# Opening of a two-block network kernel: x loaded whole ahead of the weights, angles on GpSimd, state-space steps moved

**Trace summary.** One profiled execution on the slowest core, in us unless ns is written; L12 is line 12 of the kernel. 1 busy time (PEld: TensorE's weight loads), 2 busy tenths in 40 slices (PEclk: granted clock), 3 DMA queues, 4 the chain that ended last, 5 costly groups with the idle time before them and its releaser, 6 DMA issues.

```text
span 1718.8 us, 28202 instructions
## 1 busy us (share of the span) xinstructions
PE 1333.8 (78%) x12496; PEld 927.3 (54%) x12496; DVE 576.7 (34%) x806; ACT 413.3 (24%) x506; POOL 134.7 (8%) x155
## 2 busy tenths in 40 slices
PE   7999889999899987566666665989986656656665
PEld 5688768997788853232332332778853223322232
DVE  7855775355578430000000001496430000000001
ACT  5236234443353321010101011443311000101011
POOL 0220300000024000000000000034000000000000
PEclk9999999999899989898898888999989897889887
DMA  9134243554343599999999999333699999999996
GB/s 324 50 123 147 111 166 120 176 207 156 138 147 123 207 406 426 426 428 425 428 426 426 427 425 411 135 136 123 254 398 425 424 428 424 428 425 427 426 425 290
DMA packets 86148, 516.38 MB, mean 300 GB/s; under 512 B 6336, under 2 KB 6464, under 8 KB 53056
## 3 DMA queue, kind: packets, MB, share of 16 engines
q1 hardware_dynamic: 82576, 509.20, 73.0%
q0 software_dynamic: 992, 3.42, 0.6%
q10 hardware_dynamic: 2512, 2.75, 0.5%
HBM read 514.30 MB, written 1.05 MB: 300 GB/s over the span
## 4 chain that ended last, share of the span: by engine, by line
DMA 47%; PE 38%; DVE 7%; ACT 3%; issue 3%; POOL 1%; SPq 1%; DVEq 0%; ACTq 0%; POOLq 0%
DMA ring<-in_w_down 24%; DMA ring<-in_w_gate 19%; PE dense L1457 8%; PE dense L1458 8%; PE dense L1459 8%; DMA ring<-in_w_up 2%; PE dense L1474 2%; PE bank L1935 2%; PE bank L1960 2%; ACT ring_parts L773 1%; DVE work L1292 1%; DMA ring<-in_w_in 1%; PE dense L1491 1%; DVE ring_parts L1122 1%; DVE work L1283 1%
## 5 line engine op out<-in xcount | busy, mean ns | idle before, releaser
L1935 PE MATMUL bank<-ring,work 128*32 128x256 f32 x2688 | 203.0, 456 | 146.9 <-DMA ring<-in_w_up 90.1
L1935 PEld LDWEIGHTS bank<-ring,work 128*32 128x32 f32 x2688 | 92.8, 127 | 252.5 <-DMA ring<-in_w_up 110.7
L1122 DVE TENSOR_TENSOR ring_parts<-ring,ring_parts 128x4096 fp32r<-128x4096 f32 (+1 forms) x44 | 184.7, 4207 | 109.3 <-ACT ring_parts L773 109.2
L1389 DVE TENSOR_TENSOR work<-work,bank 128x256 f32<-128x256 f32 x32 | 13.5, 422 | 569.7 <-ACT work L926 569.7
L926 ACT ACTIVATE work<-bank 128x256 f32<-128x256 f32 x32 | 12.3, 384 | 752.3 <-PE bank L1935 752.3
L773 ACT ACTIVATE ring_parts<-ring 128x4096 fp32r<-128x4096 f32 (+1 forms) x45 | 154.1, 3431 | 109.5 <-DMA ring<-in_w_in 50.7
L1935 PE MATMUL bank<-work 128*32 128x256 f32 x1408 | 108.0, 461 | 74.5 <-DMA work<-in_w_up 42.0
L1457 PE MATMUL dense<-xT_parts,ring_parts 128*128 128x256 f32 x448 | 130.4, 291 | 2.7 <-DVE ring_parts L1122 2.7
L1960 PE MATMUL bank<-ring,work 128*32 128x256 f32 x1344 | 86.7, 402 | 56.8 <-DMA ring<-in_w_down 49.7
L1459 PE MATMUL dense<-xT_parts,ring_parts 128*128 128x256 f32 x448 | 127.8, 285 | 0.0
L1935 PEld LDWEIGHTS bank<-work 128*32 128x32 f32 x1408 | 50.8, 127 | 128.2 <-DMA work<-in_w_up 53.1
(11 more groups left out here) (325 smaller groups left out, 2210.9 us busy)
## 6 DMA issues: line engine op xcount, KB each, us to landing
ring<-in_w_gate SPq DMA_DIRECT2D x42, 2048.0 KB, 40.9
ring<-in_w_up SPq DMA_DIRECT2D x42, 2048.0 KB, 40.9
ring<-in_w_down SPq DMA_DIRECT2D x42, 2048.0 KB, 40.9
work<-in_w_gate SPq DMA_DIRECT2D x22, 2048.0 KB, 40.6
work<-in_w_up SPq DMA_DIRECT2D x22, 2048.0 KB, 40.8
work<-in_w_down SPq DMA_DIRECT2D x22, 2048.0 KB, 40.7
ring<-in_w_in SPq DMA_DIRECT2D x18, 2048.0 KB, 8.4
ring<-in_even_w_in SPq DMA_DIRECT2D x10, 2048.0 KB, 9.9
```

The costliest lines, as they stand in the source:

```text
L1122: tt(lo, slot_of(u), hi.bitcast(F32), ALU.subtract).then_inc(lo_done, 1)
L1935: last = mm(WB[0][32 * q:32 * q + 32, 256 * (j % 2):256 * (j % 2) + 256], xeT[:, 4 * (j // 2) + k, :], w[:, k * D + 256 * q:k * D + 256 * ...
```

**Old kernel.**

| | us |
|---|---|
| median of three executions | 1721.05 |
| lowest, highest | 1720.64, 1723.84 |
| the profiled execution | 1720.64 |
| its span in the profile | 1718.8 |

**Computes.**

```python
def s5_ssm(u, ...):                                # u: (S, 32 groups, 16)
    lam = lax.complex(a_re, a_im)                  # 32 groups x 64 states
    dt = jnp.exp(log_dt)[:, None]
    lam_bar = jnp.exp(lam * dt)
    b_bar = ((lam_bar - 1.0) / lam)[..., None] * b_mat
    ...                                            # scan: state = lam_bar * state + b_bar u; y = C state + D u
                                                   # then gelu and a gated linear unit

def first_block(x, ...):
    for layer in range(2):
        h = rmsnorm(x, pre_norm[layer])
        y = even_mixer(h, ...) if layer == 0 else odd_mixer(h, ...)
        x = x + rmsnorm(y, post_norm[layer])
```

**Change tried.**

- x is loaded by one DMA instead of one for each half of the tokens, ahead of the vectors and the constants, and the sync queue waits for it before it issues any weight load.
- The pair masks and the router weights are loaded on ScalarE's queue as soon as x is there, instead of after the small tables of the state-space model; VectorE turns the masks into bytes earlier.
- The small vectors of the state-space model are computed after the norm of x, instead of before and between it.
- The eight transposes of the state-space input matrix come inside unit 0, ahead of its second quarter, instead of ahead of the unit.
- The angles of the cosines and sines are computed on GpSimd in four blocks, instead of on VectorE in one; so is the low part of x. ScalarE takes the four sines ahead of the copies of the transposed powers.
- VectorE takes `states(0)` ahead of the low part of unit 3 and of the blocks within a step, and the other states one place earlier too; the steps in `SSM_STEPS` have other places.

```diff
--- before.py
+++ after.py
@@ -125,8 +125,8 @@
 
 
 
-SSM_STEPS = {1: "U", 2: "G0 G1 G2 G3", 3: "G4 G5 G6 G7", 4: "V0 V1", 6: "T0 T1", 7: "T2 T3", 10: "V2", 11: "Y0", 12: "V3",
-             14: "Y1", 17: "Y2", 19: "Y3", 21: "R"}
+SSM_STEPS = {1: "U", 4: "G0 G1 G2 G3", 5: "G4 G5 G6 G7", 6: "V0 V1", 7: "T0 T1", 8: "T2 T3", 10: "V2", 11: "Y0", 12: "V3",
+             13: "Y1", 15: "Y2", 18: "Y3", 20: "R"}
 
 PAIR_STEPS = {0: "S0", 3: "T0 S1", 4: "O0", 5: "T1 S2", 6: "O1", 7: "T2 S3", 8: "O2", 9: "T3 S4", 10: "O3", 12: "T4 S5", 13: "O4",
               14: "T5 S6", 15: "O5", 16: "T6 S7", 17: "O6", 18: "T7", 19: "O7"}
@@ -421,8 +421,7 @@
         g_lo_done = sem("g_lo_done")
 
         small_in = sem("small_in")
-        x_in = [sem(f"x_in{i}") for i in range(NT)]
-        vec_in = sem("vec_in")
+        x_in = sem("x_in")
         bmat_in = sem("bmat_in")
         cmat_in = sem("cmat_in")
         pool_in = sem("pool_in")
@@ -531,11 +530,10 @@
 
         @block.sync
         def _(sp):
-            sp.dma_start(vec[:], a["vectors"]).then_inc(vec_in, 16)
-            for i in range(NT):
-                sp.dma_start(x[:, i, :], a["x"][0][i * P:(i + 1) * P, :]).then_inc(x_in[i], 16)
+            sp.dma_start(x[:], a["x"][0].rearrange("(i p) n -> p i n", p=P)).then_inc(x_in, 16)
+            sp.dma_start(vec[:], a["vectors"]).then_inc(small_in, 16)
             sp.dma_start(con[:], a["constants"]).then_inc(small_in, 16)
-
+            sp.wait_ge(x_in, 16)
             def load(u):
                 src, k, n = units[u]
                 if free_at(place[u]):
@@ -589,7 +587,7 @@
         def _(gp):
             own = Chain(gp, pool_own)
             g = nc.gpsimd
-            gp.wait_ge(x_in[0], 16)
+            gp.wait_ge(x_in, 16)
             gp.dma_start(b_rows, a["ssm_b"].rearrange("p (c f n) -> p c f n", c=4, f=2)).then_inc(bmat_in, 16)
             lo, hi = VEC["ssm_d"]
             for i in range(SL):
@@ -597,6 +595,22 @@
                              a["vectors"][:, lo:hi].rearrange("(j m) c -> m j c", j=4)).then_inc(skip_in, 16)
             gp.wait_ge(xt_ps, 4)
             gp.dma_start(cmat, a["ssm_c"].rearrange("p (f t m) -> p f t m", f=2, t=SSM_TILES)).then_inc(cmat_in, 16)
+
+            gp.wait_ge(x_hi_done, 1)
+            g.tensor_tensor(x0_lo, xT[:].rearrange("p c (i s) -> p c i s", i=NT),
+                            x0_hi.bitcast(F32).rearrange("p c (i s) -> p c i s", i=NT), ALU.subtract).then_inc(x_lo_done, 1)
+            gp.wait_ge(small_in, 32)
+            gp.wait_ge(phi_ready, 1)
+            for c in range(4):
+                angle = cs[:, :, 4 * SB * c:4 * SB * (c + 1)]
+                own.link(g.tensor_tensor(angle[:, 1, :].rearrange("p (t b) -> p t b", t=4),
+                                         cn("block_start").unsqueeze(1).to_broadcast([P, 4, SB]),
+                                         small[:, 0, 4 * c:4 * c + 4].unsqueeze(2).to_broadcast([P, 4, SB]), ALU.mult))
+                own.link(g.tensor_tensor(angle[:, 0, :], angle[:, 1, :], cn("quarter").to_broadcast([P, 4 * SB]), ALU.add))
+                own.link(g.tensor_tensor(whole, angle, cn("round").unsqueeze(1).to_broadcast([P, 2, 4 * SB]), ALU.add))
+                own.link(g.tensor_tensor(whole, whole, cn("unround").unsqueeze(1).to_broadcast([P, 2, 4 * SB]), ALU.add))
+                g.tensor_tensor(angle, angle, whole, ALU.subtract).then_inc(frac_ready, 1)
+                gp.wait_ge(frac_ready, c + 1)
 
             for w, t in enumerate((q_tok, k_tok)):
                 gp.wait_ge(dense_out, 3 + 2 * w)
@@ -666,6 +680,11 @@
         def _(act):
             own = Chain(act, act_own)
             s = nc.scalar
+            act.wait_ge(x_in, 16)
+            act.dma_start(raw_masks, a["pair_masks"]).then_inc(masks_in, 16)
+            for l in range(2):
+                act.dma_start(wr[:, l], a["w_router_2"][l].rearrange("(k p) e -> p k e", p=P)).then_inc(router_in, 16)
+
             def load_sqrt():
 
                 own.link(s.activation(warm[:], eps[:], ACT.Sqrt))
@@ -698,15 +717,16 @@
                 s.activation(dst[:, c0:c0 + 4, :], DP[u % 2 if d is None else d][:].rearrange("p b (c s) -> p (b c) s", c=2),
                              func).then_inc(dense_out, 1)
 
-            act.wait_ge(vec_in, 16)
+            act.wait_ge(eps_set, 1)
+            load_sqrt()
+            act.wait_ge(x_in, 16)
+            for i in range(NT):
+                rms(i, x[:, i, :])
+            act.wait_ge(small_in, 32)
+
             s.activation(small[:, 1, :], vc("log_dt"), ACT.Exp).then_inc(tiny, 1)
             act.wait_ge(tiny, 1)
             s.activation(small[:, 2, :], small[:, 1, :], ACT.Ln).then_inc(tiny, 1)
-            act.wait_ge(eps_set, 1)
-            load_sqrt()
-            for i in range(NT):
-                act.wait_ge(x_in[i], 16)
-                rms(i, x[:, i, :])
             act.wait_ge(tiny_v, 1)
             s.activation(small[:, 5, :], small[:, 4, :], ACT.Exp).then_inc(tiny, 1)
             act.wait_ge(tiny, 3)
@@ -715,19 +735,15 @@
             act.wait_ge(tiny_v, 2)
             s.activation(small[:, 8:10, :], small[:, 8:10, :], ACT.Sin, scale=TURN).then_inc(tiny, 1)
 
-            act.dma_start(raw_masks, a["pair_masks"]).then_inc(masks_in, 16)
-            for l in range(2):
-                act.dma_start(wr[:, l], a["w_router_2"][l].rearrange("(k p) e -> p k e", p=P)).then_inc(router_in, 16)
+            act.wait_ge(xT_ready, 4)
+            s.activation(x0_hi, xT[:], ACT.Copy).then_inc(x_hi_done, 1)
             for k in range(2):
                 act.wait_ge(bmat_ps, 1)
                 s.activation(bmat[:, 8 * k:8 * k + 8].rearrange("p t f m -> p (t f m)"), WB[k][:], ACT.Copy).then_inc(bmat_sb, 1)
 
-            act.wait_ge(xT_ready, 4)
-            s.activation(x0_hi, xT[:], ACT.Copy).then_inc(x_hi_done, 1)
-
             def sincos(c):
 
-                act.wait_ge(frac_ready, 2)
+                act.wait_ge(frac_ready, c + 1)
                 angle = cs[:, :, 4 * SB * c:4 * SB * (c + 1)]
                 s.activation(angle, angle, ACT.Sin, scale=TURN).then_inc(cs_ready, 1)
 
@@ -774,16 +790,16 @@
 
             act.wait_ge(unit_done, 1)
             s.activation(u_steps, DP[0][:].rearrange("p z (c b i) -> p (z c) i b", c=2, i=SL), ACT.Copy).then_inc(dense_out, 1)
+            act.wait_ge(masks_set, 1)
             for j in range(4):
                 blocks_in(j)
             high_part(3)
+            for c in range(4):
+                sincos(c)
             for k in range(SSM_TILES // 2):
                 bpow_transposed(k)
-            act.wait_ge(masks_set, 1)
             tok_out(1, q_tok, 0, HD ** -0.5)
             high_part(4)
-            for c in range(4):
-                sincos(c)
             tok_out(2, q_tok, 512, HD ** -0.5)
             gelu(0)
             high_part(5)
@@ -985,10 +1001,15 @@
                     normalise(i)
                     gain_out(i, name, x_lo if k == 1 else x_lo2)
 
+            for i in range(NT):
+                normalise(i)
+            dve.wait_ge(small_in, 32)
+            for i in range(NT):
+                gain_out(i, "pre0")
+
             def sm(n):
                 return small[:, n, :]
 
-            dve.wait_ge(vec_in, 16)
             dve.wait_ge(tiny, 2)
             own.link(tt(sm(3), vc("log_dt"), sm(2), ALU.subtract))
             own.link(stt(sm(3), sm(3), 1.0, sm(1), ALU.add, ALU.mult))
@@ -1011,14 +1032,12 @@
             own.link(tt(sm(8), sm(8), sm(10), ALU.subtract))
             tt(sm(9), sm(0), sm(11), ALU.subtract).then_inc(tiny_v, 1)
 
-            for i in range(NT):
-                normalise(i)
-            for i in range(NT):
-                gain_out(i, "pre0")
-
             dve.wait_ge(tiny, 4)
             own.link(tt(sm(6), sm(4), sm(6), ALU.subtract))
             own.link(stt(sm(5), sm(6), 1.0, sm(5), ALU.add, ALU.mult))
+
+            dve.wait_ge(masks_in, 16)
+            v.tensor_copy(masks[:].rearrange("p l n -> p (l n)"), raw_masks).then_inc(masks_set, 1)
 
             own.go(tt(sm(1), sm(5), sm(5), ALU.mult))
             dve.wait_ge(tiny, 5)
@@ -1041,8 +1060,6 @@
                 own.go(tt(z[:, 0], by_re[:, 0], by_im[:, 1], ALU.subtract))
                 own.link(tt(z[:, 1], by_re[:, 1], by_im[:, 0], ALU.add))
             v.memset(stat[:, 7, 0:1], 0.0).then_inc(bpow_ready, 1)
-            dve.wait_ge(masks_in, 16)
-            v.tensor_copy(masks[:].rearrange("p l n -> p (l n)"), raw_masks).then_inc(masks_set, 1)
 
             own.go(ts(sm(1), sm(3), -1.0, None, ALU.add))
             own.go(tt(sm(10), vc("a_re"), vc("a_re"), ALU.mult))
@@ -1068,19 +1085,6 @@
                 own.go(tt(z[:, 0], by_re[:, 0], by_im[:, 1], ALU.add))
                 own.link(tt(z[:, 1], by_re[:, 1], by_im[:, 0], ALU.subtract))
             v.memset(stat[:, 7, 0:1], 0.0).then_inc(cpow_ready, 1)
-            turns = lambda f: cs[:, f, :].rearrange("p (t b) -> p t b", t=SSM_TILES)
```

(26 more changed lines are left out.)

**Effect.** Run time went up by 0.68%.

The changed kernel takes 1732.84 us (median of 4, 1730.76 to 1734.45) against 1722.12 us; the ratio is 1.0068, 95% interval [1.0056, 1.0081], so it is 0.68% or about 11.7 us slower. The profiled execution took 1738.37 us. That is above the median; in its opening, which the change touches, it is 12.3 us behind the profile before, and only this part is explained here.

A forecast was written before the change was run, and what follows sets the result against it. TensorE was taken to bound the kernel from about 13 to 150 us. Terms +1.9 +1.9 -0.9 gave about +2.9 us, with about 1 us counted for a GpSimd risk; predicted 1724.9 us, range 1721 to 1732 us.

The forecast's parts named there:

- The step that failed: VectorE, in the opening: it loses some 10 us of work, off the path, so TensorE's time is not affected.
- The risk on GpSimd: GpSimd's low part of x and angles take 24 to over 60 us; TensorE could stall several us near 50 us; counted about 1 us.
- The late first unit: Start of unit 0: weight loads wait for all of x, beside masks and router rows; first unit lands 1.9 us later.
- The transposes inside unit 0: Input-matrix transposes, formerly free in the wait for weights, go inside unit 0 where nothing hides them: +1.9 us.
- The 0.9 us given back by the later power transposes: TensorE between 40 and 50 us: the later place of the power transposes gives back idle time, -0.9 us.

**Why the prediction was wrong.**

The prediction said slower, 1724.9 us in a range of 1721 to 1732 us; measured were 1732.84 us, 11.7 us more than before by the ratio instead of the 2.9 us of its sum and 1 us for a risk. The direction was right, the main term was missing.

**The main cause: VectorE is slowed by GpSimd, and its chain becomes TensorE's wait.** The step that failed said that VectorE only loses some 10 us of work, off the path. In fact the twenty angle instructions and the low part of x, moved to GpSimd, run beside VectorE's first power table. A 128x1024 product of VectorE took 1.22 us alone and up to 2.29 us beside the angles; the table took 26.2 us instead of 14.9 us. The kernel before with the same twenty instructions on GpSimd, writing only a scratch tile that nobody reads, took 1733.91 us, a ratio of 1.0069 [1.0050, 1.0087], as much as the whole change (1.0068 [1.0056, 1.0081]). Its only new long wait was 6.0 us of TensorE for VectorE near 71 to 77 us, with some 5 us at half the full clock behind it. Two forms of the changed kernel that differ only in the engine of the angles, both with the sines behind ScalarE's copies, took 1736.87 us with the angles on GpSimd (1.0075 [1.0047, 1.0104]) and 1729.19 us with them on VectorE (1.0031 [1.0021, 1.0042]), 7.7 us apart.

How two engines can slow each other is told by the Trainium skill, "SBUF — State Buffer", section "Who interferes with whom": a VectorE instruction with two inputs in SBUF contends with a GpSimd instruction that reads SBUF, and the loser blocks for the whole instruction. The trace agrees. In five forms of the changed kernel VectorE's first product was recorded from 22.92 to 25.53 us on, while GpSimd's subtraction over 2048 columns ran, and in each it ended about 1.1 us after the subtraction, near its usual 1.22 us, whatever its start. With the angles and the states' order put back, GpSimd's instruction ran from 21.62 us to 26.15 us, and VectorE's product, recorded from 25.10 us, ended at 27.23 us:

```profile
21.62 4.53 POOL L600 TENSOR_TENSOR ring_parts<-xT,ring_parts 128x2048 fp32r<-128x2048 f32 x1 [5.58 <-ACT ring_parts L726]
```

```profile
25.10 2.13 DVE L1039 TENSOR_TENSOR work<-xs,small 128x1024 f32<-128x1024 f32 x1 [4.73 <-ACT xs L729]
```

**The risk on GpSimd was seen, with the wrong mechanism.** The prediction named the angles and the sines ahead of the copies, gave 24 to over 60 us for GpSimd (x's low part and the angles took 33.9 us, 21.84 to 55.76 us) and a stall of several us near 50 us, but priced it at 1 us. The stall came: 2.0 us for the table and 4.5 us for the copy, then a quarter of 5.50 us instead of 3.44 us at the lower clock. Yet the sines' place costs nothing by itself: with the sines behind the copies, and the angles still on GpSimd, the kernel took 1736.87 us, since TensorE then waited 3.9 us for the first table and 4.0 us for the blocks within a step, which VectorE reached at 82.26 us against 82.25 us.

**The late first unit was roughly right.** Predicted: 1.9 us later; measured 2.5 us (17.41 against 14.96 us). With the loads put back alone the kernel took 1730.88 us (1.0041 [1.0026, 1.0056]), but unit 0 still started at 16.84 us. With all loads as before and only GpSimd kept busy from 18.19 us on, it started at 16.41 us. So the old loads give 14.96 to 16.41 us in two profiles, and the cost of the new ones is 1.0 to 2.5 us; whether the earlier masks (issued at 7.93 us instead of 10.32 us where the loads were put back) have a part in it is open.

**The transposes inside unit 0** were priced at their own length, 1.9 us, and took 1.04 us there. With the late start this makes the 3.5 us by which unit 0 ends later (34.03 against 30.55 us). The first quarter of unit 0 ran at the lower clock, 5.38 us, but in the kernel before it was as slow (5.1 us up to the next quarter, against 5.2 us). It took 3.69 us in the run with the angles put back, where the clock stayed at 1.00. The Trainium skill, "TensorE: Matmul & The Clock Gate", section "Part 1: The HAM clock gate", says that the throttled state is the default and that activity releases it; the rows agree in that 0.50 was granted after pauses of 2.0, 5.0 and 6.0 us. It is not the same in each execution: of four profiles with a pause of 1.7 to 2.5 us ahead of unit 0, two kept the clock at 1.00.

What the prediction left out is who waits for the transposes. VectorE's first power table needs ScalarE's copy of them, so that its chain started at 24.82 us instead of 16.31 us, 2.5 us of this with the unit itself. The 18.8 us by which VectorE reached the blocks within a step later (82.25 against 63.47 us) are about these 8.5 us, 11.3 us for the slower table, 2.6 us more between the two tables, and 5.6 us for the states that now come first, less 9.1 us for the angles and the low part of x. The late start alone need not cost: with loads and angles undone the chain started at 25.21 us and reached the blocks at 75.04 us, but TensorE waited only 0.9 us for them. No run had the transposes back ahead of unit 0.

**The 0.9 us given back by the later power transposes** did not come: in the changed kernel those transposes waited 6.8 us, so that the new places found no idle time to save. With loads and angles undone these waits came to 0.5 us instead of 1.0 us.

**The parts do not add up simply**, because TensorE waits for the later of two chains. Left of 11.7 us: 5.3 without the angles on GpSimd and with the sines last, 7.1 without the new loads, 3.3 without both. The profiles split as follows, with the start of ScalarE's high part of unit 9 as the end of the opening:

| kernel | unit 0 ends, us | from there to the high part of unit 9, us |
|---|---|---|
| before | 30.55 | 115.0 |
| before, GpSimd kept busy | 32.51 | 123.7 |
| changed | 34.03 | 123.9 |
| changed, sines last | 32.13 | 126.6 |
| changed, sines last, angles on VectorE | 32.52 | 119.9 |
| the same, order of the states as before | 34.31 | 117.4 |
| changed, old loads | 34.74 | 121.7 |
| changed, old loads, sines last, angles on VectorE | 34.42 | 115.5 |

So the change lost 3.5 us up to the end of unit 0 and 8.8 us behind it, and GpSimd's work alone, added to the kernel before, cost 8.7 us behind it. What is left without both parts sits in unit 0: 1.9 us of later start, some 0.9 us for the transposes and 1.1 us for a slower first quarter. How much of that the earlier masks cause was not run.

**What to carry to other kernels.**

- Work given to an idle GpSimd is not free for VectorE: ask which long VectorE chain runs at the same time, take the chain at 1.6 times its length (14.9 to 23.3 us here; the products in it by up to 1.9 times), and see whether the next engine still finds its result in time.
- When a wait of several us goes and the time stays, look for the next consumer of the same chain: here VectorE's arrival at the blocks stood at 82.25 us and 82.26 us in the two orders.
- Before small work is moved behind other work on one engine, ask who waits for its result. The transposes took 1.04 us inside unit 0, but VectorE's chain, which needs them, started 8.5 us later, of which only 2.5 us are the later start of the unit.
- Compare profiles from a common point inside the opening, not from 0 us: unit 0 started at 14.96 us and at 16.41 us with the same loads.

**What the runs showed of the hardware that I had not expected.**

- Both sides of the pair are slowed: GpSimd's 128x512 sum took 1.04 us beside VectorE's 128x16 instructions and 1.37 to 1.90 us beside its large ones. Even VectorE's tiny 128x16 instructions, 0.17 us alone, took up to 1.24 us there (54.55 to 55.79 us, beside GpSimd's from 54.47 to 55.76 us).
- In the changed kernel ScalarE's queue first waits for x and issues three DMAs (5.85 to 7.69 us), so that its first table load starts at 7.72 us (0.76 us before) and TensorE's first transposes at 11.85 us instead of 8.73 us. They end at 15.4 us; unit 0 did not wait for them only because its weights landed later still, at 17.3 us.
- In the kernel before, the multiplications of unit 0 followed each other every 0.43 us until about 18 us and every 0.22 us afterwards, with a granted clock of 1.00 in the records throughout; with the loads put back alone, the first quarter took 6.66 us after a pause of 5.0 us, again at a recorded 1.00. The granted clock in the records doesn't explain these two stretches. The spacing of the multiplications shows them.
